# Solving 32x32 instead of 16x16 diagonal blocks on VectorE in a hybrid RWKV-7 and forgetting-attention layer

## What was changed

The diagonal blocks become 32x32: 64 of them a group, on 64 partitions, solved in 30 steps, one in each slot from 11 to 40 instead of three in each from 11 to 15. The blocks are solved in place, the diagonal is set to one, and a transposed copy is made. SyncE moves them with 4 transfers instead of 8 each way, and returns them in slab 8 instead of slab 7. Of the two joining levels only the second is left (X in slot 50, D in slot 53).

```diff
-SB = 16
-LEVELS = 2
+SB = 32
 NC = SEQ // CH
+NI = 2 * NC
+SOLVE_STEPS = 2 * (SB - 2)
...
-SOLVE_SLOT, SOLVE_RATE = 11, 3
-X_SLOTS, D_SLOTS = (38, 50), (48, 53)
+SOLVE_SLOT = 11
+X_SLOT, D_SLOT = 50, 53
...
     def pe_levels(pe, st, g):
-        if st in X_SLOTS:
-            m = X_SLOTS.index(st)
-            if m == 0:
-                pe.wait_ge(S("solved_landed"), 128 * (g + 1))
-            else:
-                pe.wait_ge(S("T_ready"), 2 * g + 2)
+        if st == X_SLOT:
+            pe.wait_ge(S("solved_landed"), 16 * (P // SB) * (g + 1))
...
-        if st in D_SLOTS:
-            m = D_SLOTS.index(st)
-            if m > 0:
-                pe.wait_ge(S("V_ready"), 4 * g + 2)
-            pe.wait_ge(S("X_ready"), 4 * g + 2 * m + 2)
+        if st == D_SLOT:
+            pe.wait_ge(S("X_ready"), 2 * g + 2)
             yield
-            if m == 0:
-                for half in range(2):
-                    for i in halves_of[half]:
-                        both_heads(level_bank[half][:, column(i)], V_t[:, i, :], X_t[:, i, :], True, True,
-                                   S("dT_done") if i % NC == NC - 1 else None)
...
-        last_step = SOLVE_RATE * (st - SOLVE_SLOT + 1)
-        for j in range(max(1, last_step - SOLVE_RATE + 1), min(last_step, SB - 2) + 1):
+        j = st - SOLVE_SLOT + 1
+        blocks = block_t[0:P // SB * NI]
+        if 1 <= j <= SB - 2:
             n = SB - 1 - j
...
-            nc.vector.tensor_tensor(outer, block_t[:, 0:j, j:j + 1].to_broadcast([P, j, n]),
-                                    block_t[:, j:j + 1, j + 1:SB].to_broadcast([P, j, n]), ALU.mult
+                dve.wait_ge(S("solve_step"), SOLVE_STEPS * g + 2 * j - 2)
+            nc.vector.tensor_tensor(outer, blocks[:, 0:j, j:j + 1].to_broadcast([P // SB * NI, j, n]),
+                                    blocks[:, j:j + 1, j + 1:SB].to_broadcast([P // SB * NI, j, n]), ALU.mult
...
-        if st == SOLVE_SLOT + -(-(SB - 2) // SOLVE_RATE) - 1:
-            dve.wait_ge(S("solve_step"), 28 * g + 28)
-            nc.vector.tensor_tensor(solved[:, 0], block_t[:], const(C_I16, SB * SB).rearrange("p (r c) -> p r c", c=SB),
-                                    ALU.add).then_inc(S("blocks_solved"), 1)
+        if j == SB - 2:
+            dve.wait_ge(S("solve_step"), SOLVE_STEPS * (g + 1))
+            nc.vector.memset(blocks.rearrange("p r c -> p (r c)")[:, 0:SB * SB:SB + 1], 1.0
+                             ).then_inc(S("blocks_solved"), 1)
             dve.wait_ge(S("blocks_solved"), 2 * g + 1)
-            nc.vector.tensor_copy(solved[:, 1], solved[:, 0].rearrange("p r c -> p c r")).then_inc(S("blocks_solved"), 1)
+            nc.vector.tensor_copy(turned_t[0:P // SB * NI], blocks.rearrange("p r c -> p c r")
+                                  ).then_inc(S("blocks_solved"), 1)
...
-                    if s == 7:
+                    if s == 8:
                         return_blocks(g)
```

More of the change, by code:

```diff
@@ L95 @@
 C_ID, C_ONE, C_BLK, C_I64, C_MASK, C_LEVEL = 0, P, 2 * P, 3 * P, 3 * P + CH, 3 * P + 3 * CH
-C_I16 = C_LEVEL + 2 * LEVELS * CH
-C_COL = C_I16 + SB * SB
+C_COL = C_LEVEL + CH
 X_LOADS = range(0, 2), range(2, 4), range(4, 8), range(8, 12), range(12, KT)
@@ L176, in layer @@
     c_dram = f32("c_scratch", [2, 16, SEQ]).ap()
-    blocks_dram = f32("blocks_scratch", [P // SB, SB, SB, SB]).ap()
-    solved_dram = f32("solved_scratch", [P // SB, 2, SB, SB, SB]).ap()
+    blocks_dram = f32("blocks_scratch", [P // SB, NI, SB, SB]).ap()
+    solved_dram = f32("solved_scratch", [P // SB, 2, NI, SB, SB]).ap()
     at = [(nc.sbuf_base + 63) // 64 * 64]
@@ L244, in layer @@
     assert at[0] == after_probs
-    at[0] = after_keys + 4 * 4 * NC * CH
-    solved = sb("solved", [P, 2, SB, SB])
+    at[0] = home["X_t"]
+    turned_t = sb("turned_t", [P, SB, SB])
+    at[0] = home["cf"]
     block_t = sb("block_t", [P, SB, SB])
+    at[0] = home["probs_T_even"]
     outer_t = sb("outer_t", [P, SB * SB // 4])
+    assert home["probs_T_even"] - home["MR_t"] == 4 * 2 * 2 * CH and home["MR_t"] - home["cf"] == 4 * SB * SB
     at[0] = after_keys + 4 * 2 * NC * CH
@@ L737, in pe_chain @@
             if c == 0:
-                pe.wait_ge(S("V_ready"), 4 * g + 4)
+                pe.wait_ge(S("V_ready"), 2 * g + 2)
                 pe.wait_ge(S("v_st_ready"), 2 * g + 2)
@@ L917, in act_recurrence @@
         st = slot_of(s, kt)
-        if st in X_SLOTS:
-            m = X_SLOTS.index(st)
+        if st == X_SLOT:
             for half in range(2):
-                act.wait_ge(S("X_done"), 2 * (4 * g + 2 * m + half + 1))
+                act.wait_ge(S("X_done"), 2 * (2 * g + half + 1))
                 nc.scalar.activation(X_t[:, half * NC:(half + 1) * NC, :], by_chunk(level_bank[half][:]), ACT.Copy
@@ L1185, in layer @@
     LN_SLOT = 13
-    def level_mask(m, lower):
-        return repeated(C_LEVEL + (2 * m + lower) * CH, CH, NC).bitcast(U32)
+    level_mask = repeated(C_LEVEL, CH, NC).bitcast(U32)
     def dve_recurrence(dve, s, kt, g):
@@ L1210, in dve_recurrence @@
         half_of = lambda t, half: t[:, half * NC:(half + 1) * NC, :]
-        last_step = SOLVE_RATE * (st - SOLVE_SLOT + 1)
-        for j in range(max(1, last_step - SOLVE_RATE + 1), min(last_step, SB - 2) + 1):
+        j = st - SOLVE_SLOT + 1
+        blocks = block_t[0:P // SB * NI]
+        if 1 <= j <= SB - 2:
             n = SB - 1 - j
-            outer = outer_t[:, 0:j * n].rearrange("p (r c) -> p r c", c=n)
+            outer = outer_t[0:P // SB * NI, 0:j * n].rearrange("p (r c) -> p r c", c=n)
             if j == 1:
@@ L1217, in dve_recurrence @@
             else:
-                dve.wait_ge(S("solve_step"), 28 * g + 2 * j - 2)
-            nc.vector.tensor_tensor(outer, block_t[:, 0:j, j:j + 1].to_broadcast([P, j, n]),
-                                    block_t[:, j:j + 1, j + 1:SB].to_broadcast([P, j, n]), ALU.mult
+                dve.wait_ge(S("solve_step"), SOLVE_STEPS * g + 2 * j - 2)
+            nc.vector.tensor_tensor(outer, blocks[:, 0:j, j:j + 1].to_broadcast([P // SB * NI, j, n]),
+                                    blocks[:, j:j + 1, j + 1:SB].to_broadcast([P // SB * NI, j, n]), ALU.mult
@@ L1221, in dve_recurrence @@
                                     ).then_inc(S("solve_step"), 1)
-            dve.wait_ge(S("solve_step"), 28 * g + 2 * j - 1)
-            nc.vector.tensor_tensor(block_t[:, 0:j, j + 1:SB], block_t[:, 0:j, j + 1:SB], outer, ALU.add
+            dve.wait_ge(S("solve_step"), SOLVE_STEPS * g + 2 * j - 1)
+            nc.vector.tensor_tensor(blocks[:, 0:j, j + 1:SB], blocks[:, 0:j, j + 1:SB], outer, ALU.add
                                     ).then_inc(S("solve_step"), 1)
-        if st == SOLVE_SLOT + -(-(SB - 2) // SOLVE_RATE) - 1:
-            dve.wait_ge(S("solve_step"), 28 * g + 28)
-            nc.vector.tensor_tensor(solved[:, 0], block_t[:], const(C_I16, SB * SB).rearrange("p (r c) -> p r c", c=SB),
-                                    ALU.add).then_inc(S("blocks_solved"), 1)
+        if j == SB - 2:
+            dve.wait_ge(S("solve_step"), SOLVE_STEPS * (g + 1))
+            nc.vector.memset(blocks.rearrange("p r c -> p (r c)")[:, 0:SB * SB:SB + 1], 1.0
+                             ).then_inc(S("blocks_solved"), 1)
@@ L1229, in dve_recurrence @@
             dve.wait_ge(S("blocks_solved"), 2 * g + 1)
-            nc.vector.tensor_copy(solved[:, 1], solved[:, 0].rearrange("p r c -> p c r")).then_inc(S("blocks_solved"), 1)
-        if st in D_SLOTS:
-            m = D_SLOTS.index(st)
+            nc.vector.tensor_copy(turned_t[0:P // SB * NI], blocks.rearrange("p r c -> p c r")
+                                  ).then_inc(S("blocks_solved"), 1)
+        if st == D_SLOT:
             for half in range(2):
[L1234 to L1240, removed]
+                dve.wait_ge(S("dV_done"), 2 * (2 * g + half + 1))
@@ L1241, in dve_recurrence @@
                 own_wait(dve, 3 + half)
-                nc.vector.copy_predicated(half_of(V_t, half), level_mask(m, 0), by_chunk(v_bank[half][:])
+                nc.vector.copy_predicated(half_of(V_t, half), level_mask, by_chunk(v_bank[half][:])
                                           ).then_inc(S("V_ready"), 1)
@@ L1723, in take_blocks @@
             def take_blocks(g):
-                sp.wait_ge(S("blocks_stored"), 128 * (g + 1))
-                sp.dma_start(block_t[:], blocks_dram.rearrange("b i r c -> (b i) r c")).then_inc(S("blocks_landed"), 16)
+                sp.wait_ge(S("blocks_stored"), 16 * (P // SB) * (g + 1))
+                sp.wait_ge(S("c_stored"), 32)
+                sp.dma_start(block_t[0:P // SB * NI], blocks_dram.rearrange("b i r c -> (b i) r c")
+                             ).then_inc(S("blocks_landed"), 16)
             def return_blocks(g):
@@ L1730, in return_blocks @@
                 sp.wait_ge(S("blocks_cleared"), 2 * g + 2)
-                for which in range(2):
+                for which, t in enumerate((block_t, turned_t)):
```

(7 more changed lines are left out.)

## The program it belongs to

```python
def rwkv7_scan(r, w, k, v, kk, a):
    def step(state, inp):
        r_t, w_t, k_t, v_t, kk_t, a_t = inp
        sa = jnp.einsum('bhvk,bhk->bhv', state, -kk_t)
        state = (state * w_t[:, :, None, :]
                 + sa[..., None] * (kk_t * a_t)[:, :, None, :]
                 + v_t[..., None] * k_t[:, :, None, :])
        y_t = jnp.einsum('bhvk,bhk->bhv', state, r_t)
        return state, y_t
...
def reference(x, p, ...):
    u = rmsnorm(h, attn_norm_g[i]) @ w_in[i]
    y_rwkv = rwkv7_mix(u_rwkv, ...)      # 16 heads of 64, the scan above
    y_fox = fox_mix(u_fox, ...)          # 16 heads of 64, forgetting attention
    h = h + concatenate([y_rwkv, y_fox]) @ w_out[i]
    hn = rmsnorm(h, ffn_norm_g[i])
    h = h + (jax.nn.silu(hn @ w_gate[i]) * (hn @ w_up[i])) @ w_down[i]
    e = rmsnorm(p[i] @ ple_proj[i], ple_norm_g[i])
    h = h + jax.nn.sigmoid(rmsnorm(h, ple_gate_norm_g[i]) @ ple_gate_w[i] + ple_gate_b[i]) * e
```

## The kernel as it stood

| What | Value |
|---|---|
| time, median of 3 runs | 1296.29 us (1293.56 to 1296.61) |
| profiled execution, slowest core (core 2) | 1376.2 us, mean granted clock 0.838 |
| profiled execution, core 5 | 1294.1 us, mean granted clock 0.870 |
| TensorE matmul busy, page | 1229.6 us (89%) |
| VectorE busy, page | 827.7 us (60%) |
| VectorE L962, evacuation of a slab, mean | 692 ns |
| VectorE L375, half-slab subtraction, mean of `w_lo` and `w_lo_more` | 1351 and 1218 ns |

### One profiled run, no edit

The page is one execution under the profiler, slowest core; times in us unless marked ns, Lnnn a source line. Parts: engine busy times, 40 slices in busy tenths (PEclk is TensorE's granted clock), DMA queues, the critical chain, the costliest instruction groups (busy, mean ns, idle before and its releaser), DMA issues.

```text
span 1376.2 us, 20108 instructions; the slowest of 8 cores (1287.8 to 1376.2 us)
## 1 busy us (share of the span) xinstructions
PE 1229.6 (89%) x8436; PEld 945.4 (69%) x8436; DVE 827.7 (60%) x1121; ACT 629.9 (46%) x721; POOL 108.8 (8%) x180
## 2 busy tenths in 40 slices
PE   4999999999999999999999998888888777777776
PEld 2878887778876778877787765667566555555564
DVE  7766633445532556324555426776888777777776
ACT  4454123433223441224341326565777666666654
POOL 7100102011001101011101000000000000000000
PEclk9877788777777778778778997878999999999989
DMA  6532332213311122311214219997899999999991
GB/s 204 129 101 85 92 79 75 72 46 93 108 59 57 46 92 82 88 62 54 64 59 112 75 36 337 339 320 268 286 340 344 340 336 341 343 340 343 337 345 75
DMA packets 71812, 241.08 MB, mean 175 GB/s; under 512 B 31365, under 2 KB 34053, under 8 KB 50469
## 3 DMA queue, kind: packets, MB, share of 16 engines
q1 hardware_dynamic: 71722, 239.80, 53.2%
HBM read 237.61 MB, written 2.16 MB: 174 GB/s over the span
## 4 chain that ended last, share of the span: by engine, by line
PE 57%; DMA 20%; DVE 14%; ACT 5%; issue 3%; SPq 1%; POOL 0%; ACTq 0%; DVEq 0%; POOLq 0%
PE bank L383 10%; PE bank L380 10%; PE bank L384 9%; PE bank L430 8%; DMA raw_ring<-w_up 7%; DVE w_lo L1423 4%; DMA raw_ring<-w_down 3%; PE bank L1436 3%; DMA raw_ring<-w_gate 3%; DMA raw<-w_mix 3%; PE bank L1437 3%; DVE w_lo_more L1423 3%; DVE last_lo L1423 3%; PE bank L388 3%; DMA raw_ring<-ple_gate 2%
## 5 line engine op out<-in xcount | busy, mean ns | idle before, releaser
L380 PE MATMUL bank<-in_hl,w_hi 128*128 128x512 f32 x544 | 269.4, 495 | 22.2 <-DVE in_hl L1910 19.6
L383 PE MATMUL bank<-in_hl,w_hi 128*128 128x512 f32 x544 | 258.6, 475 | 0.0
L384 PE MATMUL bank<-in_hl,w_lo 128*128 128x512 f32 x544 | 243.9, 448 | 0.0
L1423 DVE TENSOR_TENSOR w_lo<-raw_ring,w_hi 128x2048 fp32r<-128x2048 f32 x73 | 167.0, 2288 | 23.0 <-ACT w_hi L1419 22.6
L380 PEld LDWEIGHTS bank<-in_hl,w_hi 128*128 128x128 f32 x544 | 123.7, 227 | 70.0 <-issue 17.8
L1419 ACT ACTIVATE w_hi<-raw_ring 128x2048 fp32r<-128x2048 f32 x73 | 139.3, 1909 | 37.3 <-DMA raw_ring<-w_down 11.7
L383 PEld LDWEIGHTS bank<-in_hl,w_hi 128*128 128x128 f32 x544 | 122.9, 226 | 29.6 <-issue 4.5
L384 PEld LDWEIGHTS bank<-in_hl,w_lo 128*128 128x128 f32 x544 | 123.5, 227 | 21.8
L369 ACT ACTIVATE w_hi<-raw 128x1024 fp32r<-128x1024 f32 x70 | 73.2, 1052 | 92.4 <-DMA raw<-w_mix 91.0
L375 DVE TENSOR_TENSOR w_lo<-raw,w_hi 128x1024 fp32r<-128x1024 f32 x70 | 94.3, 1351 | 31.8 <-ACT w_hi L369 31.7
L1436 PE MATMUL bank<-w_hi,hn_hl 128*128 128x512 f32 x208 | 92.3, 444 | 19.8 <-DVE w_lo L1423 10.5
(11 more groups left out here) (288 smaller groups left out, 2180.8 us busy)
## 6 DMA issues: line engine op xcount, KB each, us to landing
raw<-w_mix SPq DMA_DIRECT2D x104, 512.0 KB, 4.2
raw_ring<-w_down SPq DMA_DIRECT2D x40, 1024.0 KB, 21.7
raw_ring<-w_gate SPq DMA_DIRECT2D x39, 1024.0 KB, 20.7
raw_ring<-w_up SPq DMA_DIRECT2D x38, 1024.0 KB, 22.2
raw_ring<-w_out SPq DMA_DIRECT2D x14, 1024.0 KB, 16.4
raw_ring<-ple_gate SPq DMA_DIRECT2D x14, 1024.0 KB, 22.7
raw<-w_up SPq DMA_DIRECT2D x6, 1024.0 KB, 22.6
raw<-w_gate SPq DMA_DIRECT2D x5, 1024.0 KB, 19.4
```

The source lines that it names most:

```text
L380: nc.tensor.matmul(out, w_h, x_hi, start=start, stop=False, skip_group_check=True)
L383: nc.tensor.matmul(out, w_h, x_lo, start=False, stop=False, skip_group_check=True)
L384: return nc.tensor.matmul(out, w_l, x_hi, start=False, stop=stop, skip_group_check=True)
L1423: nc.vector.tensor_tensor(lo_slot(n), raw_slot(n), hi_slot(n).bitcast(F32), ALU.subtract).then_inc(lo_ready, 1)
```

## On the chip

The kernel now needs 3.8% more time.

| | before | after |
|---|---|---|
| median time, us | 1294.92 (4 runs) | 1346.66 (1345.82 to 1347.95, 4 runs) |
| ratio after to before | | 1.0383, 95% interval 1.035 to 1.0415 |
| TensorE matmul busy, core 5, whole span | 1166.6 us | 1127.8 us |
| VectorE busy, core 5, whole span | 826.1 us | 868.6 us |
| core that the rows are read from | core 5, 1294.1 us | core 0, 1332.6 us, and core 5, 1345.1 us |

The kernel became 51.7 us slower; 1316 was predicted, with a range of 1300 to 1334. In some executions the cores of one die, or some of both, run at a lower clock and the time is longer, as cores 2, 3, 6 and 7 did in the profiled execution of before; the times and ratios here leave such executions out, and the busy times above are those of core 5, not of the page of before, which shows core 2.

The account below looks back on a forecast made before the run. TensorE was taken to bound the kernel; about 6 us a group of matmuls saved against VectorE's longer solve and the way back left a loss of some 5 us a group, 20 in four: 1316 us, range 1300 to 1334.

Parts of the forecast that it names:

- the way back: Solved blocks returning through DRAM to TensorE before X: 10.4 us before, about 8.5 us forecast with half the loads.
- The matmuls saved: First X round and the two products behind the first D slot leave TensorE's path: about 6 us a group.
- The solve chain: VectorE's 60 solve operations take about 22 us instead of 6.7; blocks landed near 315.5 are solved near 346.
- The key scale: Key scale matmuls at 338.61 wait for VectorE behind 21 solve steps, staying near 338 though TensorE could arrive near 331.
- The slow clock: Slower TensorE clock behind each stall: X starts near 354.5, D ends near 361 to 363, against 356.63 before.

## Review

### Why the prediction was wrong

The direction was right and so was the cause, TensorE waiting for VectorE; one term of the sum, the way back of the solved blocks, was much too small. About 20 us of loss were forecast and 51.7 measured.

**Main cause.** TensorE, which sets the time here, waits for VectorE. The 30 solve steps take VectorE 27.6 us a group, with its other work between them, where the 14 old steps took 6.7; the solved blocks come back behind that, and TensorE's two waits for these results grew from 14.6 to 71.3 us over the four groups. With the 60 solve operations left out, and the diagonal and the transposed copy done at once, the kernel took 1262.73 us, 0.9747 of the kernel before, against 1.0383 with them. Over these four groups TensorE of the changed kernel hardly waits for weights (1.1 us at most on any core), so later loads are not the cause.

**The matmuls saved: about right.** The forecast took about 6 us a group, 24 in all, off the path. With the first joining level left out of the kernel before, the time fell to 0.9843 (0.9797 to 0.9889), about 20 us.

**The solve chain: about right.** The forecast reckoned 0.155 us plus 1 ns an element; operations of 240 elements took 0.40 us. It put 30.5 us between the landing of the blocks and the end of the transposed copy, though its own terms add up to about 28; 29 passed from the first solve operation to that end. Counted from the start of the Gram products the copy was ready 1.0 us sooner than forecast. The forecast let the chain begin at the landing of the blocks; in the trace VectorE waits 1.70 us in the middle of it for TensorE to end a slab, and from there the chain runs without a wait.

**The key scale: right in kind.** These matmuls, which need a result that VectorE computes behind 21 solve steps, were to wait for it, some 7 us a group; TensorE waited 22.6 us for it in four groups. In the second group the wait was 4.4 us: of the removed matmuls only the first burst lies ahead of this place, the 128 of the first D slot lie behind it. With these matmuls moved six steps later the time stayed, at 1.0397 of before: the wait turned up in front of the next matmuls that need VectorE.

**The way back: this step failed.** The solved blocks go through DRAM back to TensorE's tiles before X, the first joining matmuls that need them, can start. The forecast shortened the old 10.4 us for this to 8.5, because there are half as many loads. It took 14.85 us, 6.35 more than forecast in this group; at that rate four groups make 25 us, most of the missing 32. The sum counted transfers and did not look at the shape of the store. Each old store ran over 8 pieces of 16 rows of 1 KB, and the later one landed in 3 us; the new ones run over 4 pieces of 16 rows of 4 KB, use 0.22 of the 16 DMA engines, and the later one takes 8.02 us. With the same rows as one run it took 3.63 us at a share of 0.83, and with two pieces 13.29 us at a share of 0.12. With the one run the kernel took 1331.42 to 1334.15 us, 1.0252 of before instead of 1.0383, so the shape of the store alone is about 17 us, some 9 to 25 by the two intervals. The rest of this step is in the loads: from the end of the store to the X matmuls passed 6.2 us against 6.8 before, 0.6 less where about 2 were taken off.

The Trainium skill, page "DMA: Bandwidth & Descriptors", section "Why a DMA increments its semaphore by 16 and not by 1", says that a transfer uses the largest number of engines up to 16 that divides the slowest dimension of both access patterns. By that rule the store would use 8 engines before, 4 after, 2 in two pieces and 16 as one run. The traces agree: while the stores run, the share of the 16 engines is 0.49 before, 0.22 after, 0.12 in two pieces and 0.83 as one run.

**The slow clock: a little too small.** From the start of X to the end of D, the last joining matmuls, the forecast allowed 6.5 to 8.5 us; 8.8 passed, against 6.3 before. After the longest wait the granted clock was 0.51 for 6.5 us of busy TensorE.

The terms close on the path of this group: X started 9.6 us later than before, counted from the start of the Gram products, where 4.2 were forecast (6.35 more on the way back, 1.0 less in the solve), and D ended 2.5 us further behind X than before. That is the 12.0 us measured; the forecast had about 5. Over the four groups on core 5 TensorE is idle 71.7 us of these stretches instead of 14.5 and busy 185.0 instead of 197.3; that it gains only 12 us there and not 24 is put down to the lower clock, by difference. These stretches hold 44.9 of the 51.7 us, and the other 7 stay open.

### What to carry to other kernels

Work taken off a busy engine gains only what the other engine's replacement leaves free: count the replacement as a chain up to the moment at which the busy engine needs its result, transfers included, and add the slow clock behind a wait. When a transfer changes shape, read its outermost dimension, not only its bytes and how many transfers there are: here four pieces made the store take 8.02 us where one run of the same rows took 3.63. When several waits follow each other towards one late result, shortening an early one can move the time elsewhere, as it did here; the late result has to come sooner.

### What the runs showed of the hardware that was not expected

Two stores of 256 KB each to DRAM, in rows of 4 KB and issued one behind the other, took a time that followed the pieces of their outermost dimension: the later one landed 13.29 us after its issue with 2 pieces, 8.02 us with 4 and 3.63 us as one run of 64 rows, at shares of 0.12, 0.22 and 0.83 of the 16 DMA engines.
